# Reordering the vector, scalar and GpSimd work inside the software-pipelined up-projection loop of a two-layer diffusion backbone

**Profile.** The page is one execution under the profiler, slowest core; times in us unless marked ns, Lnnn a source line. Parts: engine busy times, 40 slices in busy tenths (PEclk is TensorE's granted clock), DMA queues, the critical chain, the costliest instruction groups (busy, mean ns, idle before and its releaser), DMA issues.

```text
span 1633.0 us, 28193 instructions
## 1 busy us (share of the span) xinstructions
PE 1579.0 (97%) x9688; PEld 1390.6 (85%) x9688; DVE 1283.2 (79%) x2255; ACT 792.0 (49%) x1483; POOL 392.6 (24%) x302
## 2 busy tenths in 40 slices
PE   8999998999799999999999999999979999999998
PEld 6788897788799999888878889967779999997886
DVE  7876586867899999966678567978678999998575
ACT  6432225648465556533373323373665556564333
POOL 0030041001455555200000400700034555541000
PEclk9999999999899999999999999999989999999999
DMA  9443365351132222454514414726312223235451
GB/s 370 126 132 95 100 212 163 84 163 52 52 89 80 88 79 88 142 163 159 149 39 142 136 53 150 261 88 156 71 39 78 89 78 90 80 92 176 123 187 65
DMA packets 65494, 195.04 MB, mean 119 GB/s; under 512 B 15361, under 2 KB 16769, under 8 KB 65153
## 3 DMA queue, kind: packets, MB, share of 16 engines
q1 hardware_dynamic: 50114, 175.54, 35.5%
q10 hardware_dynamic: 15296, 18.39, 3.5%
HBM read 187.05 MB, written 6.85 MB: 119 GB/s over the span
## 4 chain that ended last, share of the span: by engine, by line
PE 74%; DVE 12%; ACT 5%; issue 3%; DMA 1%; ACTq 1%; POOL 1%; DVEq 0%; SPq 0%; POOLq 0%
PE bank L2083 13%; PE bank L2084 13%; PE bank L2085 13%; PE bank L2550 8%; PE bank L2552 8%; PE bank L2551 8%; DVE w_lo L1939 2%; DMA raw<-in_stream 1%; DVE w_lo L1355 1%; PE bank L2363 1%; ACT sp L1160 1%; PE bank L2350 1%; PE bank L2105 1%; PE bank L2247 1%; DVE ada_sq L1366 1%
## 5 line engine op out<-in xcount | busy, mean ns | idle before, releaser
L780 ACT ACTIVATE w_hi<-raw 128x1024 fp32r<-128x1024 f32 (+1 forms) x120 | 123.2, 1029 | 395.0 <-PE bank L2085 325.2
L1355 DVE TENSOR_TENSOR w_lo<-raw,w_hi 128x1024 fp32r<-128x1024 f32 (+1 forms) x128 | 161.2, 1265 | 168.1 <-ACT w_hi L780 167.9
L2083 PE MATMUL bank<-w_hi,aT_lo 128*128 128x512 f32 x560 | 226.5, 404 | 2.3 <-DVE aT_lo L1785 2.0
L2084 PE MATMUL bank<-w_lo,aT_hi 128*128 128x512 f32 x560 | 221.4, 395 | 0.0
L2085 PE MATMUL bank<-w_hi,aT_hi 128*128 128x512 f32 x560 | 220.9, 394 | 0.0
L2550 PE MATMUL bank<-aT_hi,w_lo 128*128 128x322 f32 x640 | 200.3, 313 | 21.1 <-DVE s_lo L1935 17.8
L2551 PE MATMUL bank<-aT_lo,w_hi 128*128 128x322 f32 x640 | 200.0, 313 | 0.0
L2552 PE MATMUL bank<-aT_hi,w_hi 128*128 128x322 f32 x640 | 199.4, 312 | 0.0
L1254 ACT ACTIVATE w_hi<-raw 128x512 fp32r<-128x512 f32 x200 | 118.1, 627 | 115.5 <-POOL raw L663 113.0
L2083 PE MATMUL bank<-w_hi,m_lo 128*128 128x512 f32 x400 | 158.7, 397 | 2.8 <-DVE m_lo L1984 2.5
L2084 PE MATMUL bank<-w_lo,m_hi 128*128 128x512 f32 x400 | 157.3, 393 | 0.0
(11 more groups left out here) (275 smaller groups left out, 3836.0 us busy)
## 6 DMA issues: line engine op xcount, KB each, us to landing
raw<-in_stream SPq DMA_DIRECT2D x304, 512.0 KB, 3.7
lead<-in_lead SPq DMA_DIRECT2D x16, 512.0 KB, 10.5
bias<-in_bias ACTq DMA_DIRECT2D x8, 896.0 KB, 10.2
na_v<-vn ACTq DMA_DIRECT2D x2, 1280.0 KB, 5.7
x<-in_xs SPq DMA_DIRECT2D x4, 512.0 KB, 12.3
vt<-na_v ACTq DMA_DIRECT2D x16, 128.0 KB
gb_mix<-gates ACTq DMA_DIRECT2D x2, 1024.0 KB, 6.4
gb_ffn<-gates ACTq DMA_DIRECT2D x8, 256.0 KB, 4.5
```

What stands on the lines that cost most here:

```text
L780: act.activation(w_hi[:, g % 4, 0:n], raw[:, s % 4, 0:n], ACT.Copy).then_inc(hi_done, 1)
L1355: dve.tensor_tensor(w_lo[:, g % 4, 0:n], raw[:, s % 4, 0:n], w_hi[:, g % 4, 0:n].bitcast(F32), ALU.subtract).then_inc(raw_free[s % 4], 1)
L2083: pe.matmul(out, ll, rh, start=start, stop=False)
L2084: pe.matmul(out, lh, rl, start=False, stop=False)
```

**Old kernel.**

| what | value |
|---|---|
| median of three runs | 1634.79 us (1633.98 to 1636.58) |
| profiled execution | 1634.79 us, span 1633.0 us |
| PE busy | 1579.0 us, 97% of the span |
| DVE busy | 1283.2 us, 79% |
| ACT busy | 792.0 us, 49% |
| POOL busy | 392.6 us, 24% |
| chain that ended last | PE 74%, DVE 12%, ACT 5%, issue 3% |

**Task.**

```python
D_MODEL, D_FF, CONV_W = 1024, 2816, 3      # 128 context tokens + 512 latent tokens
def _conv_ffn(h, w_up, conv_w, conv_b, w_down):
    T = h.shape[1]
    u = h @ w_up
    pad = CONV_W // 2
    up = jnp.pad(u, ((0, 0), (pad, pad), (0, 0)))
    u = sum(up[:, i:i + T] * conv_w[i] for i in range(CONV_W)) + conv_b
    a, gate = jnp.split(u, 2, axis=-1)
    return (jax.nn.silu(gate) * a) @ w_down
```

**Patch.** The same operations run, each as often as before and on the same engine and data; what changes is their order in three engines' lists, and one semaphore count. In the loop body VectorE takes the gate half of the convolution (`column_conv(i, e, 1)`) after `block_low` of blocks 6, 0 and 1 and after `first_with_sixth`, where it was before all of them; it takes `block_low` 0 before 1, and `value_early` after `block_low` 2 and 3. ScalarE takes `block_high(6)` between the two `column_mid`, `block_high(0)` before `keep_first`, and `gate_silu` after `block_high` 1, 2 and 3. GpSimd multiplies by the gate of a pair (`gated`) at the end of that pair's turn, where it did that for the pair before in the middle. TensorE's wait for the low part of block 0 follows the new order.

```diff
--- before.py
+++ after.py
@@ -666,7 +666,8 @@
                     pool.wait_ge(t3_done, at(t3_done, layer, nth(i, e) + 1))
                     pool.tensor_tensor(spare(e), spare(e), raw[:, 2 * e, W:2 * W], ALU.subtract).then_inc(t4_done, 1)
 
-                def gated(q, e):
+                def gated(i, e):
+                    q = pair_of(i, e)
                     pool.wait_ge(silu_done, at(silu_done, layer, q + 1))
                     t_ = m[:, bass.ds(q, 1), :]
                     pool.tensor_tensor(t_, t_, cvg[:, e:e + 1, :], ALU.mult).then_inc(m_done, 1)
@@ -682,21 +683,22 @@
                 pool.tensor_tensor(s_sum[:, 0], h_part(0, 1), s_sum[:, 1], ALU.subtract).then_inc(s_sum_done, 1)
                 third_sum(1, 0)
                 fourth_sum(1, 0)
-                gated(0, 0)
+                gated(None, 0)
                 pool.wait_ge(w_used, at(w_used, layer, W_UP0 + G_ONE))
                 second_sum(1, 1)
                 third_sum(1, 1)
                 fourth_sum(1, 1)
+                gated(None, 1)
                 with pool.Fori(1, NSP // 2) as i:
                     for e in range(2):
                         pool.wait_ge(c_sum, at(c_sum, layer, 5 * nth(i, e) + 5))
                         first_sum(i + 1, e)
                         second_sum(i + 1, e)
-                        gated(pair_of(i, e) - 1, 1 - e)
                         third_sum(i + 1, e)
                         fourth_sum(i + 1, e)
-                for q in range(KF - 3, KF):
-                    gated(q, q % 2)
+                        gated(i, e)
+                gated(NSP // 2, 0)
+                gated(NSP // 2, 1)
 
         def tile_done(b, tt, layer):
 
@@ -1292,14 +1294,15 @@
                 with act.Fori(1, NSP // 2) as i:
                     for e in range(2):
                         column_mid(i, e, 0)
+                        block_high(6, *after(i, e))
                         column_mid(i, e, 1)
-                        block_high(6, *after(i, e))
+                        block_high(0, i + 1, e)
                         keep_first(*after(i, e))
-                        block_high(0, i + 1, e)
-                        block_high(1, i + 1, e)
+                        for n in range(1, 4):
+                            block_high(n, i + 1, e)
                         gate_silu(i, e)
-                        for n in range(2, 6):
-                            block_high(n, i + 1, e)
+                        block_high(4, i + 1, e)
+                        block_high(5, i + 1, e)
                 last = NSP // 2
                 column_mid(last, 0, 0)
                 block_high(6, last, 1)
@@ -2017,17 +2020,18 @@
                     for e in range(2):
                         gate_early(i, e)
                         column_conv(i, e, 0)
+                        block_low(6, *after(i, e))
+                        block_low(0, i + 1, e)
+                        block_low(1, i + 1, e)
+                        first_with_sixth(*after(i, e))
                         column_conv(i, e, 1)
-                        block_low(6, *after(i, e))
-                        block_low(1, i + 1, e)
-                        block_low(0, i + 1, e)
-                        first_with_sixth(*after(i, e))
                         with_seventh(*after(i, e))
                         gate_late(*after(i, e))
                         gate_sum(*after(i, e))
+                        for n in range(2, 4):
+                            block_low(n, i + 1, e)
                         value_early(*after(i, e))
-                        for n in range(2, 5):
-                            block_low(n, i + 1, e)
+                        block_low(4, i + 1, e)
                         value_late(*after(i, e))
                         block_low(5, i + 1, e)
                 last = NSP // 2
@@ -2553,7 +2557,7 @@
                     i_.then_inc(blk_mm, 1)
 
                 def low_ready(n, i, e):
-                    pe.wait_ge(blk_lo, at(blk_lo, layer, 5 * nth(i, e) + max(n, 1) + 1))
+                    pe.wait_ge(blk_lo, at(blk_lo, layer, 5 * nth(i, e) + n + 1))
 
                 def a_part(r, k):
                     part = (slice(None), slice(HP * k, HP * (k + 1)), slice(HZ * r, HZ * (r + 1)))
```

**Predicted.** The prediction took TensorE to bound the loop, with nothing gained in the steady part or at the end and 0.2 us per layer at the start, 0.4 us in all: 1634.4 us, between 1632.6 and 1636.8 us.

**Effect.** The kernel now needs 1.7% more time.

The kernel became slower: 1664.17 us median (1663.58 to 1664.59, four runs) against 1635.64 us before in the same comparison, a ratio of 1.0174 with a 95% interval of 1.0158 to 1.0191. The forecast was 1634.4 us and no measurable change.

A forecast was written before the change was run, and what follows sets the result against it.

The forecast's parts named there:

- What bounds the loop: In the reordered loop: TensorE bounds it, 12.42 us per pair of 84 matmuls; DVE is busy 185.2 of 200 us.
- That the change can only move waits in the steady part, worth nothing: Loop's steady part: no work is removed, so only waits of DVE, ACT and POOL move, which have slack; gain nothing.
- The strongest way to the other side: Each loop turn: an added 0.5 us wait, as for block 1's low part, costs 7 us in all; 1642 us.
- The gain at the loop's start: First turn of each layer: `first_with_sixth` wait goes, `gate_sum` wait of about 1.5 us comes; 0.2 us per layer gained.

**Why the prediction was wrong.**

**What bounds the loop: right for the kernel before, and close to its edge.** The forecast said that TensorE bounds the loop with 12.42 us per pair of columns (84 matmuls at 147.8 ns), and that VectorE's turn, its list for one pair, takes 12.13 us and leaves only 0.29 us. In the changed kernel VectorE bounds the loop: TensorE was busy for 192.6 of a 200 us stretch where it had been busy for all of it. With the gate product, GpSimd's multiplication by the gate (`gated`), cut to 2 of 642 columns of the changed kernel, TensorE was busy for all of the stretch again and the kernel took 1631.87 us, against 1634.89 us for the kernel before in that comparison.

**That the change can only move waits in the steady part, worth nothing: the step that failed.** The forecast took each instruction's duration as fixed and asked only for new waits on semaphores. What changed was a duration. The main cause of the 28.5 us is that VectorE's subtractions for the low parts of the weight blocks, which read two SBUF tensors, are held up while GpSimd's gate product, which reads SBUF too, is running. Before, the gate product ran beside the gate half of the convolution, which reads a PSUM bank and is not held up (1.83 us with it). After, it starts just ahead of the subtractions for blocks 2 and 3, and the pair takes 2.56 in place of 1.28 us. VectorE's turn grew from 12.13 to 13.19 us, by 1.06. Counted from start to start, its seven subtractions grew from 4.51 us in the loop's first turn before to 5.62 us, by 1.11, and the rest of the turn shrank by 0.05. It is 1.11 and not 1.28 because a smaller hold-up went and another came: the three subtractions for blocks 2 to 4 had taken 2.18 us beside GpSimd's fourth sum, and 1.89 without it, while the pair for blocks 6 and 0 now takes 1.40 us beside the second sum. The excess of the turn over TensorE's 12.42 is 0.77 us; times the 38 pairs for which TensorE waited, that is 29 us, and the two loops grew by 29.2 us.

The Trainium skill, on its page "SBUF — State Buffer", section "Who interferes with whom", states: "A DVE instruction with two SBUF inputs contends with a GpSimd instruction that reads SBUF". The runs agree, with 2.56 against 1.28 us for the pair. The same section says that an instruction of VectorE with at most one SBUF input, outside the 2-port performance modes, does not contend, and here the trace agrees as well, with 1.83 us for the four convolution instructions, beside the gate product and away from it.

**How firmly this is shown.** In the changed kernel with the gate product at half width the product was 0.69 us shorter, and so was the pair; the turn was 12.50 us and the kernel took 1636.32 us. With only GpSimd's part of the change on the old kernel it took 1679.54 us, and with only that part undone on the new one 1668.52 us, each time with the long subtractions exactly where the gate product fell. The 44.7 and 33.6 us that these two lost against the kernel before are close to the excess of their turns (13.55 and 13.28 us) over 12.42, times 38: 43 and 33 us. With the gate product cut away, all the new orders together cost nothing (1631.87 us). What the new order of ScalarE's list does by itself was not isolated.

**The strongest way to the other side: right direction and sensitivity, wrong cause, too small and too unlikely.** The forecast named an extra wait of 0.5 us per turn, on a high part made by ScalarE, with 1642 us; it gave a chance of 0.11 to all that is slower by over 0.2%. That wait did not come: the trace after shows no idle time ahead of the subtraction for block 1. What came was 1.06 us per turn, from GpSimd's hold-up of the subtractions. The margin of 0.29 us should have asked for more doubt than that.

**The gain at the loop's start: the waits moved as forecast, the gain cannot be told apart.** The forecast said that TensorE's waits, one in each layer, for `first_with_sixth` (1.73 and 1.55 us) would go and that waits of about 1.5 us for `gate_sum` would take their place, ahead of the seventh product, leaving 0.2 us per layer. With the gate product at half width the waits for `first_with_sixth` are gone and TensorE waits for `gate_sum` twice, 2.8 us in all, close to the forecast. The forecast's sum put the seventh product of the kernel before at 447.16 us and the trace has it at 447.28, so its terms give 0.3 us. That gain cannot be told apart in either kernel with a smaller gate product: TensorE began the seventh product of layer 0's first turn 27.50 us after the layer's first product with half the gate product and 25.90 us with it cut, against 27.13 us before, as the hold-ups ahead of the loop move it by more. In the changed kernel itself the gate product of the second pair now also falls on three subtractions ahead of the loop (3.81 us, before 2.44), and TensorE waits 0.99 us in layer 0 and 0.76 us in layer 1 for a copy of ScalarE there instead.

**It could have been read before.** The trace of the kernel before held the collision at its full size once per layer, ahead of the loop, and in parts within the loop, where the slack took it up: one subtraction took 1.00 us (at 540.92) beside the end of the gate product (539.80 to 541.38). Ahead of the loop, GpSimd and VectorE, kernel before:

```profile
419.19 2.00 POOL L672 TENSOR_TENSOR m<-m,cvg 128x642 f32<-128x642 f32 x1 [1.97 <-ACT cvg L1215]
```
```profile
419.71 2.04 DVE L1939 TENSOR_TENSOR w_lo<-raw,w_hi 128x512 fp32r<-128x512 f32 x1
421.67 1.77 DVE L1939 TENSOR_TENSOR w_lo<-t_even,w_hi 128x512 fp32r<-128x512 f32 x1
```

A subtraction that takes 0.68 us alone took 2.04 beside the gate product; the next one took 1.77 beside GpSimd's second sum (421.15 to 422.87). The same line's median was 684 ns with a maximum of 2089, and its mean 763: a spread that asks who was running when it was long. This also bears on the 3.0 us by which the kernel with the cut product beat the one before. There this subtraction took 0.68 us, and VectorE's first turn began 18.05 us after TensorE's first product of layer 0 in place of 19.21, so 1.16 us sooner. The two loops were 250.9 and 251.0 us long in place of 252.0 each. That is 2.1 of the 4.9 us between the two profiled executions (spans of 1628.1 and 1633.0 us; the first was the fastest of its ten runs). Where the rest lies was not looked for, and none of it was isolated.

**What to carry to other kernels.**

In a loop where two engines are within a few per cent of each other, write beside every instruction of VectorE what GpSimd runs at that time, and where each reads from; moving an instruction of either changes durations, not only waits. Put GpSimd's long SBUF work beside VectorE instructions that read PSUM, and pair the two lists anew whenever either moves: here moving GpSimd's instruction alone cost 44.7 us, the orders of VectorE and ScalarE alone 33.6, and all together 28.5. In this kernel a maximum three times the median in one group of instructions was the sign of such collisions: look up what ran beside the long ones before calling a reordering free.

**What the runs showed of the hardware.**

- The hold-up is nearly exclusive: alone, the product (1.57 us) and a pair of subtractions (1.28 us) take 2.85 us one after the other, and side by side in the changed kernel they took 2.72 us from the product's start at 540.76 to the pair's end at 543.48. With only GpSimd's part of the change undone, the product started at 535.80 with a subtraction of VectorE under way since 535.60, and ended at 537.82; VectorE's pair then ended at 538.38. The pair took 2.78 us in place of 1.28 and the product 2.02 in place of 1.57.
- Who starts first decided what GpSimd lost in these cases: with the gate product 0.16 us ahead it took 1.57 us, with a subtraction 0.20 us ahead of it 2.02. VectorE lost more than GpSimd in both, 1.28 and 1.5 us for the pair, the latter with 0.25 us of another GpSimd sum at its start. The Trainium skill states on its page "SBUF — State Buffer", section "Who interferes with whom": "Issue order, not op shape, decides who blocks." The runs agree for GpSimd's side.
- The gate product is not the only instruction of GpSimd that holds such subtractions up: in the changed kernel with the gate product cut, a pair took 2.18 us beside the second sum of weight blocks, in place of 1.28.
- Subtractions that took 40.5 us longer in all (200 instructions) cost the kernel 28.5 us, since the first 0.29 us of each turn were slack.
